# The rotation's swapped rows by transfers within SBUF, the mask by VectorE, and all rows of x loaded at once

## The chip, the cores and the metric

One core of a Trainium2 chip runs the kernel. It has TensorE (PE, matrix products, with PEld its weight loads), VectorE (DVE), ScalarE (ACT), GpSimd (POOL) and SyncE (SP, which issues most transfers). The engines work side by side and wait for each other by semaphores. The metric is the device time of one execution in microseconds: 2932.96 us, the median of three runs from 2931.4 to 2934.43.

## The reference

Ten stages over x of 512 positions by 1024 columns, all in float32. Two layers of a first block run (gated feed-forward, a mix of short convolution and gated causal attention over 8 heads, cross attention to a memory, feed-forward), then a differential attention layer, then a stick-breaking attention layer. Cut to what the change touches:

```
# mix: 8 heads of 64, causal
s = q @ k.T * scale + c_q - c_k;  p = softmax(where(kpos <= qpos, s, -inf));  y = p @ v

# diff: 8 heads, two maps each of 64; the first 16 of each 64 columns are rotated
t1, t2 = t[..., :8], t[..., 8:16]
rot = concat([t1 * cos - t2 * sin, t1 * sin + t2 * cos])
a = softmax(where(kpos <= qpos, q1 @ k1.T * scale, -inf)) - lam * softmax(where(..., q2 @ k2.T * scale, -inf))

# stick-breaking: 16 heads of 64
log_beta = log_sigmoid(z);  log_1mb = where(kpos < qpos, log_sigmoid(-z), 0)
a = where(kpos < qpos, exp(log_beta + cumsum_from_the_right(log_1mb) - log_1mb), 0)
```

## The kernel before

x stands transposed in SBUF: eight tiles of 128 columns by 512 positions. Every float32 operand is split into a high part (rounded to the type fp32r) and a low part, and a product is three PE products (L1498 to L1500). A weight unit of 128x1024 numbers is loaded by SP into one of three places of RAW; ACT makes its high part WH (`split`, L1848), DVE its low part WL (`low`, L2215), with four places for the parts. XH (ACT, L1863) and XL (DVE, L2225) are the parts of x. `Plan.lay` writes the order of the whole program down by hand. Each engine goes through that list and executes the kinds that it knows, so on one engine everything is in that order; `later` puts a step a number of ticks behind, where a tick is 256 columns of a main product, and `due` brings it forward.

*The opening.* Rows of x are the first four units: they go through RAW's three places, so the fourth waits for the first to be turned. PE turns each row (`xin`, L1516), DVE and ACT copy it to x. The gains, lambda and biases come by 29 small loads (`small`); `tables` turns them between the third row and the fourth. Splits begin after the fourth row, four at a time, and XH, XL and the squares follow (`post`). The squares are summed by POOL (L2745), and PE's `norm_a` (L1587) needs the sum after the first two chunks of products.

*Scores.* A head pair has four rows of 128 positions; a score (`ms` in mix, `ds` in diff, `bs` in sb) multiplies 128 positions of q with 128 to 512 of k for two heads at once, in halves of PE's rows (L1740). `pair_masks` then adds a matrix of 0 and -1e30 to the last 128 columns of each head by a product with the identity (L1745, L1746). In mix and diff DVE takes the maximum (L2374, L2562), ACT the exponentials (L1979, L2094). In sb ACT writes sigmoid(-z) to OM and sigmoid(z) to BE, DVE runs products of OM from the right (`bsc`, L2643), POOL multiplies the two (`bmul`, L2829). PE turns the result two rows later, three in sb (L1504), and DVE's low part of the turned row (`btl`, L2650) frees PE's banks. Each mix has 16 scores, diff and sb 32 each.

*The rotation.* For k and q of each of diff's 8 head pairs ACT squares (L2073) and copies scaled (`dsq`, L2078) into S; PE sums the squares (L1690), DVE turns the sums to means (L2529), POOL to inverse roots (L2809). PE multiplies S by a matrix that swaps rows 0 to 7 with rows 8 to 15 of each half (`drot`, L1696, plain float32, so two records each). POOL multiplies S by the cosines (L2815), DVE the swapped rows by the sines (L2541), and DVE adds them (L2547).

Of the kernel before, what the change touches and what calls it, by code (L numbers as in the profile page):

```python
# [108 lines left out]
class Plan:  # L109


    def __init__(self, a):
# [5 lines left out]
        self.splitting = False  # L118
# [62 lines left out]
    def plan_units(self):  # L181
        a = self.a
        for r in range(4):
            self.unit(("x", r), a["x"][0, r * 128:(r + 1) * 128, :].rearrange("p (k c) -> p k c", c=128), kind="x")
# [83 lines left out]
    def pump(self):  # L268

        moved = True  # L270
        while moved:
# [9 lines left out]
            if n < self.loads and self.splitting:  # L281
                if self.units[n][3] in ("x", "mem"):
# [93 lines left out]
    def lay(self):  # L376
# [45 lines left out]
    def ffn(self, s):  # L422
# [21 lines left out]
        self.norm_a(s)  # L444
        pend = self.stream(iter(()), 1)
        for c in range(1, NF // 2):
            g = self.mm(ch["g", c])
            if c == 1:
                for _ in range(8):
                    next(g)  # L450
                self.norm_b(s)
                self.add("barrier", (s,))
# [330 lines left out]
    def diff(self, s):  # L783
# [10 lines left out]
        def shape_up(w, t):  # L794
# [5 lines left out]
            self.later(10, "drot", k, "dr")  # L800
# [76 lines left out]
        self.add("mq", (s,), "mask")  # L877
# [161 lines left out]
    def stick(self, s):  # L1039
# [37 lines left out]
        def att(n0, n1):  # L1077

            for n in range(n0, n1):
# [14 lines left out]
                if n < 32:  # L1094
# [4 lines left out]
                    self.later(5, "bsc", (s, n), "fac")  # L1099
# [17 lines left out]
        self.add("mq", (s,), "mask", "zero")  # L1117
# [44 lines left out]
def program(nc, a, consts, out):  # L1162
    P = Plan(a)
    order, chunks, units = P.order, P.chunks, P.units
    with ExitStack() as ctx:
# [76 lines left out]
        ROT = AR[:, 21632:21760]  # L1242
        MASK = AR[:, 21504:21632]
        CB = [AF[:, i * T:i * T + T] for i in range(2)]
# [56 lines left out]

        def qk_gain(w):

            return QG if w == "q" else GB[:, 26:27]
# [41 lines left out]

        def x_row(r):

            return S[2 + r % 2].rearrange("p (i c) -> p i c", i=2)
# [3 lines left out]
        id_in, blk_in, dconst_in, gains_in, gains_pool = (semaphore(n) for n in ("id_in", "blk_in", "dconst_in", "gains_sp", "gains_pool"))  # L1353
# [7 lines left out]
        def gains_ready(on):  # L1361
            on.wait_ge(gains_in, 16 * (n_small - n_small // 3 - 1))
            on.wait_ge(gains_pool, 16 * (n_small // 3 + 1))
# [65 lines left out]
        def _(sp):  # L1429
# [3 lines left out]
            def load(n):  # L1433
                if n >= NRAW:
                    u = n - NRAW
                    key, _, _, kind = units[u]
                    if kind == "x":
                        on.wait_ge(*sg["xin"].at(key[1]))
                    elif kind == "mem":
# [5 lines left out]
            def setup():  # L1445
                sp.dma_start(AF[:, 0:256], consts[:, C_ID:C_ID + 256]).then_inc(id_in, 16)

            def setup2():
# [3 lines left out]
                for i, (dst, src) in enumerate(small()):  # L1452
                    if i % 3 != 1:
# [9 lines left out]
            def dconst(s):  # L1463
# [3 lines left out]
                sp.dma_start(AF[:, 1152:1280], consts[:, C_ROT:C_ROT + 128]).then_inc(dconst_in, 16)  # L1467
# [21 lines left out]
        def _(pe):  # L1489
# [29 lines left out]

            def tables():  # L1520
                gains_ready(on)
                pe.transpose(PS[7][:, 0:128], AF[:, 256:384], ID)
                pe.transpose(PS[7][:, 128:256], AF[:, 384:512], ID).then_inc(sg["tpe"].up())
                on.wait_ge(*sg["tlt"].at())
                pe.matmul(PS[7][:, 256:257], AF[0:1, 896:1024], LT[0:1, 0:1], start=True, stop=True).then_inc(sg["tlm"].up())
                on.wait_ge(*sg["lam"].at())
# [189 lines left out]
            def ds(s, n):  # L1716
                N = pair_scores(s, n)
                pair_masks(s, N).then_inc(sg["score"].up(s, n))
# [8 lines left out]
            def pair_scores(s, n):  # L1727
# [9 lines left out]
                for q, k in ((sl + 1, sl + 2), (sl, sl + 3), (sl, sl + 2)):  # L1737
                    for hh in range(2):
                        r = slice(64 * hh, 64 * hh + 64)
                        pe.matmul(PS[4 + hh][:, 0:N], QK[r, q, qs], QK[r, k, 0:N], start=q == sl + 1, stop=False)  # L1740
                return N

# [1121 lines left out]
```

## Time and profile before

| what | us |
|---|---|
| median of three runs | 2932.96 |
| the profiled execution | 2934.57 |
| its span, first to last instruction | 2932.6 |
| PE busy | 2873.5 (98%) |
| DVE busy | 1646.3 (56%) |
| ACT busy | 1092.7 (37%) |
| POOL busy | 391.6 (13%) |

Busy time says how long an engine had something under way; PE's products overlap, so a busy PE need not be at its peak. Names such as L1740 are lines of the kernel before. Where a view gives the clock, 1.00 is TensorE at 2.4 GHz and 0.50 at 1.2 GHz; a mean between them mixes both.

### The profile page before, as it was taken

The page shows a single profiled execution, that of the slowest core. Times are in us where ns is not written, and L with a number is a line of the kernel's source. Part 1 is how long each engine was busy: PE and PEld are TensorE (multiplying, and loading weights), DVE is VectorE, ACT ScalarE, POOL GpSimd, SP SyncE. Part 2 cuts the span into 40 slices and gives each one's busy share as a digit, 9 for nine tenths or more (in the row PEclk, how much of TensorE's full clock was granted, in tenths as well). Part 3 has the DMA queues.
Part 4 walks back from the last instruction along what each step waited for, and adds up shares of the span by engine and source line. Part 5 has one row for each costly group of instructions (what it writes and reads, how often), then busy time and mean ns, then how long its engine had stood idle before and what let it go on. Part 6 is the DMA issues. An engine that isn't in the chain of part 4 may idle for free.

```text
span 2932.6 us, 35223 instructions
## 1 busy us (share of the span) xinstructions
PE 2873.5 (98%) x14464; PEld 2386.4 (81%) x14464; DVE 1646.3 (56%) x2299; ACT 1092.7 (37%) x1700; POOL 391.6 (13%) x262
## 2 busy tenths in 40 slices
PE   7999999999999999999999999999999999999998
PEld 6888888888888888888887889888888777678777
DVE  5554346675455533655246675554533666667884
ACT  4332234454332322323234454422323444444542
POOL 2000111220100001000011220100001321144430
PEclk8999999999999999999999999999999999999999
DMA  3332332233233233232323233233223212122221
GB/s 126 100 101 90 97 88 72 65 122 108 83 97 101 90 101 97 94 100 83 108 75 89 65 107 117 82 107 101 94 94 94 65 59 60 48 81 65 61 70 51
DMA packets 301359, 257.16 MB, mean 88 GB/s; under 512 B 10871, under 2 KB 299536, under 8 KB 301200
## 3 DMA queue, kind: packets, MB, share of 16 engines
q1 hardware_dynamic: 300880, 254.90, 27.9%
q8 instruction: 114, 1.87, 0.3%
q14 instruction: 45, 0.37, 0.0%
q0 software_dynamic: 320, 0.03, 0.0%
HBM read 252.79 MB, written 2.10 MB: 87 GB/s over the span
## 4 chain that ended last, share of the span: by engine, by line
PE 89%; DVE 6%; issue 2%; ACT 2%; POOL 1%; SPq 0%; DMA 0%; POOLq 0%; ACTq 0%; DVEq 0%
PE PS L1498 27%; PE PS L1500 27%; PE PS L1499 27%; PE PS L1740 2%; PE PS L1504 2%; DVE WL L2215 2%; PE PS L1745 1%; DVE AF L2643 1%; PE PS L1696 1%; PE PS L1587 1%; PE PS L1787 0%; PE PS L1786 0%; DVE AR L2650 0%; POOL SC L2753 0%; PE PS L1746 0%
## 5 line engine op out<-in xcount | busy, mean ns | idle before, releaser
L2215 DVE TENSOR_TENSOR WL<-RAW,WH 128x1024 fp32r<-128x1024 f32 x480 | 618.9, 1296 | 570.1 <-ACT WH L1848 569.8
L1498 PE MATMUL PS<-XH,WL 128*128 128x512 f32 x2256 | 899.5, 399 | 9.0 <-issue 9.0
L1500 PE MATMUL PS<-XH,WH 128*128 128x512 f32 x2256 | 881.7, 391 | 0.0
L1499 PE MATMUL PS<-XL,WH 128*128 128x512 f32 x2256 | 880.8, 390 | 0.0
L1848 ACT ACTIVATE WH<-RAW 128x1024 fp32r<-128x1024 f32 x448 | 465.5, 1044 | 1022.7 <-PE PS L1500 1010.0
L1498 PEld LDWEIGHTS PS<-XH,WL 128*128 128x128 f32 x2256 | 425.5, 189 | 91.7 <-issue 9.9
L1500 PEld LDWEIGHTS PS<-XH,WH 128*128 128x128 f32 x2256 | 424.4, 188 | 91.2
L1499 PEld LDWEIGHTS PS<-XL,WH 128*128 128x128 f32 x2256 | 425.6, 189 | 81.2 <-issue 0.5
L1498 PE MATMUL PS<-AR,WL 128*128 128x512 f32 (+1 forms) x1216 | 465.0, 382 | 5.7 <-DVE AR L2431 3.0
L1500 PE MATMUL PS<-AR,WH 128*128 128x512 f32 (+1 forms) x1216 | 460.6, 379 | 0.0
L1499 PE MATMUL PS<-AR,WH 128*128 128x512 f32 (+1 forms) x1216 | 460.4, 379 | 0.0
L2745 POOL TENSOR_TENSOR SC<-SC 128x512 f32<-128x512 f32 x70 | 119.3, 1704 | 1627.4 <-ACT SC L1872 1622.8
L1498 PEld LDWEIGHTS PS<-AR,WL 128*128 128x128 f32 x1216 | 229.3, 189 | 49.4 <-issue 7.2
L1500 PEld LDWEIGHTS PS<-AR,WH 128*128 128x128 f32 x1216 | 229.1, 188 | 43.2
L1499 PEld LDWEIGHTS PS<-AR,WH 128*128 128x128 f32 x1216 | 229.4, 189 | 40.9
L1498 PE MATMUL PS<-WH,XL 128*128 128x256 f32 x384 | 113.9, 297 | 0.0
L1500 PE MATMUL PS<-WH,XH 128*128 128x256 f32 x384 | 108.6, 283 | 0.0
L1499 PE MATMUL PS<-WL,XH 128*128 128x256 f32 x384 | 108.6, 283 | 0.0
L2284 DVE TENSOR_TENSOR AF<-PS,RB 128x512 f32<-128x512 f32 x88 | 60.4, 687 | 85.5 <-PE PS L1500 85.5
L2297 DVE TENSOR_TENSOR AR<-AF,AR 128x512 fp32r<-128x512 f32 x88 | 60.9, 693 | 61.4 <-ACT AR L1909 61.4
L2278 DVE TENSOR_TENSOR SC<-PS,RB 128x512 f32<-128x512 f32 x88 | 60.1, 687 | 62.9 <-PE PS L1500 45.0
L1909 ACT ACTIVATE AR<-AF 128x512 fp32r<-128x512 f32 x88 | 55.4, 629 | 98.5 <-DVE AF L2292 98.5
(253 smaller groups left out, 3073.5 us busy)
## 6 DMA issues: line engine op xcount, KB each, us to landing
RAW<-in_w_ffn_gu_dram SPq DMA_DIRECT2D x176, 512.0 KB, 3.5
RAW<-in_w_ffn_down_dram SPq DMA_DIRECT2D x80, 512.0 KB, 3.4
RAW<-in_w_mix_in_dram SPq DMA_DIRECT2D x48, 512.0 KB, 3.9
RAW<-in_w_xkv_dram SPq DMA_DIRECT2D x32, 512.0 KB, 3.4
RAW<-in_a_w_in_dram SPq DMA_DIRECT2D x32, 512.0 KB, 3.9
RAW<-in_w_mix_out_dram SPq DMA_DIRECT2D x16, 512.0 KB, 3.5
RAW<-in_w_xq_dram SPq DMA_DIRECT2D x16, 512.0 KB, 4.4
RAW<-in_w_xo_dram SPq DMA_DIRECT2D x16, 512.0 KB, 3.5
```

Of the source, the lines that this page charges most:

```text
L1498: pe.matmul(o, ll, rh, start=start, stop=False, skip_group_check=skip)
L1499: pe.matmul(o, lh, rl, start=False, stop=False, skip_group_check=skip)
L1500: return pe.matmul(o, lh, rh, start=False, stop=stop, skip_group_check=skip)
L1504: t = pe.transpose(PS[b][:, i * 128:(i + 1) * 128], src[:, i * 128:(i + 1) * 128], ID)
L1740: pe.matmul(PS[4 + hh][:, 0:N], QK[r, q, qs], QK[r, k, 0:N], start=q == sl + 1, stop=False)
L1848: act.activation(h, src, ACT.Copy).then_inc(sg["wh"].up(n))
L1909: act.activation(AH[:, f, :], AF[:, (f % 2) * T:(f % 2) * T + T], ACT.Copy).then_inc(sg["fh"].up(s, f))
L2215: dve.tensor_tensor(l, raw_slot(n), F(h), ALU.subtract).then_inc(sg["wl"].up(n))
L2278: dve.tensor_tensor(S[f % 2], PS[C.banks[f % 2]][:, :], RB[:, :], ALU.mult).then_inc(sg["fs"].up(s, f))
L2284: dve.tensor_tensor(w, PS[C.banks[f % 2]][:, :], RB[:, :], ALU.mult).then_inc(sg["fu"].up(s, f))
L2297: dve.tensor_tensor(AL[:, f, :], AF[:, (f % 2) * T:(f % 2) * T + T], F(AH[:, f, :]), ALU.subtract).then_inc(sg["fl"].up(s, f))
L2745: pool.tensor_tensor(S[5], S[5], square_of(m), ALU.add).then_inc(sg["acc"].up(s, m))
```

## The change

Three parts. The four rows of x are loaded at once to places of their own, the weights start in RAW at once, the first 16 gains come first and alone, and the tables are made behind the first norm. The mask is no product any more: DVE adds it to the scores in PSUM in mix and diff, and in sb the scan takes 1 where a position is masked (`GONE`) and a product with 0 or 1 (`LEFT`) clears the masked part of BE. And the swapped rows of the rotation are four transfers of 8x512 within SBUF, issued by ACT, into one buffer that k and q take in turn.

```diff
@@ lay
         for i in range(3):
             self.add("xin", (i,), "xin", "xv", "xa")
-            self.raw_done(("x", i))
-        self.add("tables", (), "tls", "tlx", "tlt", "tpe", "tlm", "lam")
+            if i == 1:
+                self.add("gains", (), "gpe", "gains")
+        self.splitting, self.most = True, 1
+        self.pump()
         self.add("xin", (3,), "xin", "xv", "xa")
-        self.splitting = True
-        self.raw_done(("x", 3))
-        self.post(0, range(KT))
+        for ms in (range(4), range(4, KT)):
+            self.most = 1 + ms[0] // 4
+            self.pump()
+            self.ready(ms[0] // 4)
+            for m in ms:
+                self.add("xh", (0, m), "xh")
+            for m in ms:
+                self.add("xl", (0, m), "xl")
+        self.most = None
+        self.pump()
+        for m in range(KT):
+            self.add("sq", (0, m), "sq", *(("acc",) if m else ()))
@@ shape_up
-            self.later(10, "drot", k, "dr")
+            self.later(3, "swap", k, "dr")
@@ SP
             def setup():
-                sp.dma_start(AF[:, 0:256], consts[:, C_ID:C_ID + 256]).then_inc(id_in, 16)
+                sp.dma_start(AF[:, 0:128], consts[:, C_ID:C_ID + 128]).then_inc(id_in, 16)
+                for r in range(4):
+                    sp.dma_start(in_row(r), a["x"][0, r * 128:(r + 1) * 128, :]).then_inc(row_in[r], 16)
@@ PE
-            def drot(w, t):
-                on.wait_ge(*sg["mask"].at(STAGES.index("diff")))
-                on.wait_ge(*sg["dm"].at(w, t))
-                pe.matmul(d_bank(w, t), F(ROT), S["qk".index(w)], start=True, stop=True).then_inc(sg["dr"].up(w, t))
...
-            def pair_masks(s, N):
-                on.wait_ge(*sg["mask"].at(s))
-                pe.matmul(PS[4][:, N - 128:N], IDR[:, :], MASK, start=False, stop=True)
-                return pe.matmul(PS[5][:, N - 128:N], IDR[:, :], MASK, start=False, stop=True)
@@ ACT
+            def swap(w, t):
+                z, done = S["qk".index(w)], sg["dr"].up(w, t)
+                if t or w == "q":
+                    on.wait_ge(*sg["dsn"].at(*(("k", t) if w == "q" else ("q", t - 1))))
+                else:
+                    on.wait_ge(*sg["zero"].at(STAGES.index("diff")))
+                on.wait_ge(*sg["dg"].at(w, t))
+                for b in (0, 64):
+                    act.dma_start(F(SWAP[b:b + 8, :]), z[b + 8:b + 16, :]).then_inc(done, 16)
+                    act.dma_start(F(SWAP[b + 8:b + 16, :]), z[b:b + 8, :]).then_inc(done, 16)
@@ DVE, ms and ds
+                on.wait_ge(*sg["mask"].at(s))
+                d = PSUM[:, 4:6, N - 128:N]
+                dve.tensor_tensor(d, d, F(MASK).unsqueeze(1).to_broadcast([128, 2, 128]), ALU.add).then_inc(me.up())
+                on.wait_ge(*me.last())
@@ DVE, dsin
-                on.wait_ge(*sg["dr"].at(w, t))
-                on.wait_ge(dconst_in, 48)
-                dve.tensor_tensor(z, z, SIN, ALU.mult).then_inc(sg["dsn"].up(w, t))
+                on.wait_ge(*swapped(w, t))
+                on.wait_ge(*sg["dm"].at(w, t))
+                on.wait_ge(dconst_in, 32)
+                dve.tensor_tensor(z, F(SWAP), SIN, ALU.mult).then_inc(sg["dsn"].up(w, t))
@@ DVE, bsc
                     c = OM[n % 2][:, hh, T - N:T][:, ::-1]
-                    t = dve.tensor_tensor_scan(c, c, ONE.to_broadcast([128, N]), 1.0, ALU.mult, ALU.mult)
+                    t = dve.tensor_tensor_scan(c, c, F(GONE[:, T - N:T])[:, ::-1], 1.0, ALU.mult, ALU.max)
                 t.then_inc(sg["fac"].up(s, n))
+                on.wait_ge(*sg["sbe"].at(s, n))
+                d = BE[n % 3][:, :, T - 128:T]
+                dve.tensor_tensor(d, d, F(LEFT).unsqueeze(1).to_broadcast([128, 2, 128]), ALU.mult).then_inc(sg["bel"].up(s, n))
@@ POOL, dsin
-                on.wait_ge(*sg["dr"].at(w, t))
+                on.wait_ge(*swapped(w, t))
@@ POOL, bmul
-                on.wait_ge(*sg["sbe"].at(s, n))
+                on.wait_ge(*sg["bel"].at(s, n))
```

ACT at the start of the program, before (X is x, WH a weight unit's high part, XH that of x, SC<-X a square):

```order
L1822 ACTIVATE IDR<-AF 128x128
L1827 ACTIVATE X<-PS 128x4x128 x3
L1832 ACTIVATE SM<-SM 1x2
L1827 ACTIVATE X<-PS 128x4x128
L1848 ACTIVATE WH<-RAW 128x1024 x4
L1863 ACTIVATE XH<-X,GA 128x512 x8
L1872 ACTIVATE SC<-X 128x512 x8
```

The same place after (lines are those of the changed kernel):

```order
L1852 ACTIVATE X<-PS 128x4x128 x3
L1872 ACTIVATE WH<-RAW 128x1024
L1852 ACTIVATE X<-PS 128x4x128
L1888 ACTIVATE XH<-X,GA 128x512 x4
L1872 ACTIVATE WH<-RAW 128x1024
L1888 ACTIVATE XH<-X,GA 128x512 x4
L1872 ACTIVATE WH<-RAW 128x1024 x2
L1897 ACTIVATE SC<-X 128x512 x8
```

Of four splits ahead of the first XH one is left, and the tables' exponential (SM<-SM) is gone from between the rows.

ACT in diff after, around the copies of k and then of q of the second head pair (SC<-PS are the squares and the scaled copies, AR<-SC the high part of k, the DMA rows the swap):

```order
L2097 ACTIVATE SC<-PS 128x512
L2102 ACTIVATE SC<-PS,GB 128x512
L2112 DMA AR<-SC 8x512
L2113 DMA AR<-SC 8x512
L2112 DMA AR<-SC 8x512
L2113 DMA AR<-SC 8x512
L2129 ACTIVATE AF,SM<-PS,SM 128x384 x2
L2139 ACTIVATE AR<-PS 128x2x128
L1872 ACTIVATE WH<-RAW 128x1024
L2129 ACTIVATE AF,SM<-PS,SM 128x512 x2
L2097 ACTIVATE SC<-PS 128x512
L2102 ACTIVATE SC<-PS,SM 128x512
```

The swap of k stands right behind its scaled copy, ahead of the next exponentials (L2129); that of q stands behind the high part of k, which follows the last row shown. Nothing else moved there.

DVE in sb before, around a row of 512 keys (the scan prints as SCALAR_TENSOR_TENSOR AF<-AF; WL is a weight unit's low part, AR<-PS,AR of 128x2x256 the copy that frees PE's banks):

```order
L2643 SCALAR_TENSOR_TENSOR AF<-AF,SM 128x512 x2
L2657 TENSOR_TENSOR AF<-PS,RB 128x512
L2662 TENSOR_TENSOR AF<-AF,PS 128x512
L2215 TENSOR_TENSOR WL<-RAW,WH 128x1024
L2650 TENSOR_TENSOR AR<-PS,AR 128x2x256
```

And after:

```order
L2701 SCALAR_TENSOR_TENSOR AF<-AF,AR 128x512 x2
L2705 TENSOR_TENSOR SC<-SC,AR 128x2x128
L2718 TENSOR_TENSOR AF<-PS,RB 128x512
L2723 TENSOR_TENSOR AF<-AF,PS 128x512
L2255 TENSOR_TENSOR WL<-RAW,WH 128x1024
L2711 TENSOR_TENSOR AR<-PS,AR 128x2x256
```

The product with `LEFT` (SC<-SC,AR) stands behind each pair of scans, ahead of the weights and the copy.

## Rows read from the trace of the kernel before

**Rows 1.** The page, parts 1 and 4: busy time, and the chain by engine.
```profile
PE 2873.5 (98%) x14464; PEld 2386.4 (81%) x14464; DVE 1646.3 (56%) x2299; ACT 1092.7 (37%) x1700; POOL 391.6 (13%) x262
...
PE 89%; DVE 6%; issue 2%; ACT 2%; POOL 1%; SPq 0%; DMA 0%; POOLq 0%; ACTq 0%; DVEq 0%
```

**Rows 2.** Stages: us, busy time (instructions) by engine, PE clock, DMA share, GB/s.
```profile
422.00:566.00 144.00, 143.86 (x798) 116.71 (x797) 100.04 (x174) 66.68 (x134) 24.52 (x19) 1.00 0.28 81
...
2284.00:2541.00 257.00, 247.91 (x1427) 197.18 (x1427) 175.97 (x366) 114.22 (x246) 55.02 (x40) 0.98 0.19 58
2541.00:2886.00 345.00, 328.97 (x1853) 269.03 (x1853) 255.73 (x324) 159.99 (x251) 136.40 (x74) 0.99 0.22 65
```

**Rows 3.** Timeline of the opening: start, duration (us), instruction, idle time before it.
```profile
1.19 1.37 SPq L1443 DMA_DIRECT2D RAW<-in_x_dram  x3
...
5.13 4.29 PE L1516 MATMUL PS<-IDR,RAW 128*128 128x128 f32 x24 [5.13 <-DMA RAW<-in_x_dram]
...
18.37 1.22 DVE L2215 TENSOR_TENSOR WL<-RAW,WH 128x1024 fp32r<-128x1024 f32 x1 [0.88 <-ACT WH L1848]
...
24.12 4.99 ACT L1863 ACTIVATE XH<-X,GA 128x512 fp32r<-128x512 f32 x8
...
25.71 0.76 PE L1498 MATMUL PS<-XH,WL 128*128 128x512 f32 x1 [9.02 <-issue]
...
30.31 11.52 POOL L2745 TENSOR_TENSOR SC<-SC 128x512 f32<-128x512 f32 x7 [23.63 <-ACT SC L1872]
```

**Rows 4.** SP's load of the third row of x, issue to landing.
```profile
DMA to landing us min/median/max: 5.8/5.8/5.8
```

**Rows 5.** Timeline of PE behind a score in diff.
```profile
2307.27 0.33 PE L1745 MATMUL PS<-AR,IDR 128*128 128x128 f32 x1
...
2307.55 0.44 PE L1498 MATMUL PS<-XH,WL 128*128 128x512 f32 x1
2307.83 0.40 PE L1499 MATMUL PS<-XL,WH 128*128 128x512 f32 x1
2308.06 0.39 PE L1500 MATMUL PS<-XH,WH 128*128 128x512 f32 x1
```

**Rows 6.** Groups by form: busy us, mean ns, idle before, releaser.
```profile
L2650 DVE TENSOR_TENSOR AR<-PS,AR 128x256 fp32r<-128x256 f32 x16 | 6.8, 423 | 1.3 <-ACT AR L2144 1.0
```

**Rows 7.** The chain that ended last, in time: the rotation's product.
```profile
2376.01 0.86 PE PS L1696 x2
...
2490.96 0.99 PE PS L1696 x2
```

**Rows 8.** PE's waits in diff: us in total, times, longest.
```profile
PE PS L1696 <- DVE SM L2529: 4.4, 5, 1.0
```

**Rows 9.** Two short stretches of diff, columns as in rows 2.
```profile
2329.00:2332.40 3.40, 2.82 (x5) 1.50 (x5) 1.23 (x3) 0.00 (x0) 2.14 (x2) 0.53 0.33 116
2431.40:2434.80 3.40, 3.38 (x7) 2.02 (x8) 2.64 (x7) 0.94 (x2) 2.92 (x2) 0.53 0.37 110
```

**Rows 10.** Timeline of one rotation in diff.
```profile
2343.10 0.70 ACT L2078 ACTIVATE SC<-PS,GB 128x512 f32<-128x512 f32 x1
...
2348.33 1.28 POOL L2815 TENSOR_TENSOR SC<-SC,AF 128x512 f32<-128x512 f32 x1
...
2350.66 0.69 DVE L2541 TENSOR_TENSOR PS<-PS,AF 128x512 f32<-128x512 f32 x1
```

**Rows 11.** DMA issues of the opening: KB each, us to landing.
```profile
AF<-in_consts_dram SPq DMA_DIRECT2D x1, 128.0 KB, 2.1
...
SM<-in_consts_dram SPq DMA_DIRECT2D x1, 4.0 KB, 5.8
```

**Rows 12.** PE's waits in sb: us in total, times, longest.
```profile
PE PS L1504 <- DVE AR L2650: 7.0, 5, 1.8
```

**Rows 13.** Timeline of sb: POOL's product and DVE's low part beside it.
```profile
2788.40 2.38 POOL L2829 TENSOR_TENSOR SC<-SC,AF 128x1024 f32<-128x1024 f32 x1 [13.58 <-DVE AF L2643]
2788.82 3.05 DVE L2215 TENSOR_TENSOR WL<-RAW,WH 128x1024 fp32r<-128x1024 f32 x1
```

More of the change, by code:

```diff
@@ L280, in pump @@
             n = self.splits
-            if n < self.loads and self.splitting:
-                if self.units[n][3] in ("x", "mem"):
+            if n < self.loads and self.splitting and (self.most is None or n < self.most):
+                if self.units[n][3] == "mem":
                     self.splits += 1
@@ L444, in ffn @@
         self.norm_a(s)
+        if s == 0:
+            self.add("tables", (), "tls", "tlx", "tlt", "tpe")
         pend = self.stream(iter(()), 1)
@@ L451, in ffn @@
                 self.norm_b(s)
+                if s == 0:
+                    self.add("lam", (), "tlm", "lam")
                 self.add("barrier", (s,))
@@ L876, in diff @@
         self.add("norm2a", (s,), "na2", "ms2", "pw2", "ep2", "rcol2")
-        self.add("mq", (s,), "mask")
+        self.add("mq", (s,), "mask", "zero")
         for w, b in (("k", bk), ("q", bq)):
@@ L1116, in stick @@
         self.add("barrier", (s,))
-        self.add("mq", (s,), "mask", "zero")
+        self.add("mq", (s,), "mask", "zero", "tri")
         for w, t in (("q", 0), ("k", 0), ("q", 1)):
@@ L1352, in program @@
         raw_in = [semaphore(f"raw{i}") for i in range(NRAW)]
-        id_in, blk_in, dconst_in, gains_in, gains_pool = (semaphore(n) for n in ("id_in", "blk_in", "dconst_in", "gains_sp", "gains_pool"))
+        row_in = [semaphore(f"row{i}") for i in range(4)]
+        id_in, blk_in, dconst_in, gains_in, gains_pool, first_in = (
+            semaphore(n) for n in ("id_in", "blk_in", "dconst_in", "gains_sp", "gains_pool", "first_in"))
         shape_in = semaphore("shape")
@@ L1725, in dt, with pair_scores @@
                 free[6] = [sg["pl"].at(s, n)]
-            def pair_scores(s, n):
+            def pair_scores(s, n, last=True):
                 t, i = divmod(n, 4)
@@ L1739, in pair_scores @@
                         r = slice(64 * hh, 64 * hh + 64)
-                        pe.matmul(PS[4 + hh][:, 0:N], QK[r, q, qs], QK[r, k, 0:N], start=q == sl + 1, stop=False)
-                return N
-            def pair_masks(s, N):
-                on.wait_ge(*sg["mask"].at(s))
-                pe.matmul(PS[4][:, N - 128:N], IDR[:, :], MASK, start=False, stop=True)
-                return pe.matmul(PS[5][:, N - 128:N], IDR[:, :], MASK, start=False, stop=True)
+                        w = pe.matmul(PS[4 + hh][:, 0:N], QK[r, q, qs], QK[r, k, 0:N], start=q == sl + 1, stop=last and q == sl and k == sl + 2)
+                return w
             def bs(s, n):
-                N = pair_scores(s, n)
-                pair_masks(s, N).then_inc(sg["score"].up(s, n))
+                pair_scores(s, n).then_inc(sg["score"].up(s, n))
                 free[4] = free[5] = [sg["sbe"].at(s, n)]
             def ms(s, n):
-                N = pair_scores(s, n)
+                pair_scores(s, n, False)
+                N = 128 * (n % 4 + 1)
                 on.wait_ge(*sg["mask"].at(s))
@@ L1759, in ms @@
                     r = slice(64 * hh, 64 * hh + 40)
[L1760 to L1761 removed]
+                    w = pe.matmul(PS[4 + hh][:, 0:N], EH[r, h:h + 1].to_broadcast([40, 128]), NC[r, 0:N], start=False, stop=True)
+                w.then_inc(sg["score"].up(s, n))
                 free[4] = free[5] = [sg["exps"].at(s, n)]
@@ L2560, in ds @@
                 m = slice(2 * (n % 2), 2 * (n % 2) + 2)
+                N = 128 * (i + 1)
                 on.wait_ge(*sg["score"].at(s, n))
-                dve.reduce_max(MX, PSUM[:, 4:6, 0:128 * (i + 1)], AX).then_inc(me.up())
+                on.wait_ge(*sg["mask"].at(s))
+                d = PSUM[:, 4:6, N - 128:N]
+                dve.tensor_tensor(d, d, F(MASK).unsqueeze(1).to_broadcast([128, 2, 128]), ALU.add).then_inc(me.up())
+                on.wait_ge(*me.last())
+                dve.reduce_max(MX, PSUM[:, 4:6, 0:N], AX).then_inc(me.up())
                 on.wait_ge(*me.last())
```

90 lines of the change are left out of this document (54 added, 36 removed).

## The prediction

> **What bounds the kernel now.** I read the page first. TensorE (PE) is busy 98% of the span, and the chain that ended last lies on it for 89% [rows 1]. So an instruction taken off PE is worth its time wherever PE does not wait. The stage table comes next. In the first gated attention (mix_0, 422 to 566 us) PE is busy 143.86 of 144 us beside a VectorE (DVE) at 100.04. In the differential stage (2284 to 2541) it is busy 247.91 of 257, and in the stick-breaking stage (2541 to 2886) 328.97 of 345, with DVE at 176 and 256 [rows 2]. A saving in the first goes to the end almost whole; in the last two it may meet DVE. The opening is the other loss. PE turns three rows of x from 5.13, yet its first weight product starts at 25.71 [rows 3].
>
> **The opening.** Before, the fourth row of x and the weights wait for a place in RAW and for the constants' tables. ACT then splits four weight units ahead of the eight XH, which start only at 24.12 [rows 3]. After, four rows of x and three weight units are issued at once, one split stands ahead of XH, and the tables come behind the first norm. The first load wakes PE at 5.13. The third, issued near 2.1 (three issues in 1.37 us), lands 5.8 later, at 7.9 [rows 3, 4]. That is 1.4 us a load, so the fourth row lands near 9.3 and the first weights near 10.7. PE turns the fourth row while it waits for those weights. Then ACT's split, a pass over as many elements as DVE's low part, takes some 1.1 (to 11.8) and the low part 1.22 (to 13.0), beside ACT's last copy of x and first XH. One XL, of half as many elements, 0.65 and 0.2 of handing over put the first product at 13.9: 11.8 us earlier [rows 3]. Next in line is the sum of squares. POOL ends it 16.1 us after the first product now (30.31 + 11.52). After, ACT comes to the squares 6.6 us behind the first product (seven XH of 0.62, an eighth of 4.99, and three splits, from 13.0) instead of 3.3, so it ends 19.4 behind. PE needs it after 96 products at 0.23 [rows 5], 22 us. So it is hidden by some 3 us. SP's small loads move behind the first three weight loads, and none is needed before that norm. Bounds: 9.5 (loads at 2 us each) to 13.
>
> **The mask off PE.** One score's two mask products start at 2307.27, and the next product at 2307.55: 0.28 us a score [rows 5]. There are 96 scores, 16 in each mix, 32 in diff and 32 in sb, so 9.0 us for each third. In mix and diff DVE instead adds the mask in PSUM over 128x256. Its nearest row, one PSUM and one SBUF operand of that size, is 0.42 us [rows 6]; with the wait on itself some 0.5. The score is released 0.28 earlier, so the softmax is 0.2 us later a row. In mix DVE is idle 44 of 144 us and probabilities are turned two rows later, so this hides, but for the tail of each mix: 9.0 less 1.0 is 8.0. Bounds 6 to 9.
>
> **The rotation off PE.** In the chain the product's two records hold PE 0.86 to 0.99 us where it does not wait [rows 7]; 16 times 0.93 is 14.9. PE also waits 4.4 us for its mean squares (DVE L2529) ahead of it [rows 8]. That wait goes, but DVE is then late for the next thing PE asks of it, so I count half, 2.2. Beside two of these waits the granted clock is at its lower level, 1.2 GHz: a mean of 0.53 from 2329.0 to 2332.4 and from 2431.4 to 2434.8 [rows 9], where PE works at half speed, 1.7 us lost each. I count one of the two as gone: 1.7.
>
> In its place ACT issues four transfers behind the scaled copy. At 2343.10 + 0.70 that copy ends. POOL takes the product with the cosine at 2348.33 and DVE the one with the sine at 2350.66 [rows 10]. No row shows a transfer within SBUF. An issue takes 0.46 on SP [rows 3], so four are 1.8 us, to 2345.6. A 128 KB constant alone landed in 2.1 us, a 4 KB one behind the rows of x in 5.8 [rows 11]. I take 2.1, since diff moves little (DMA share 0.19 [rows 2]): 2347.7, in time by 0.6 for POOL and 2.9 for DVE. The other end, 5.8, makes POOL 3 us late. ACT spends 16 x 1.8 = 29 us of its 143 idle. Queued behind a swap on ACT are the exponentials of the next row, which have two rows of slack. A swap of q also waits for the sine product of k, but the next thing ACT has to do there (the high part of k) comes behind that product anyway.
>
> DVE pays here. The sine product now has two SBUF operands (it had PSUM), and it starts when POOL's cosine product does, since both wait for the same transfers. DVE's low part, two SBUF operands too, takes 1.22 us alone [rows 3] and 3.05 beside a POOL product [rows 13]. The Trainium skill names the cause (GPSIMD Engine Reference, 1. Specifications): POOL shares its SBUF interfaces with VectorE, with contention for DVE instructions that have two SBUF inputs. The trace agrees. By that rule the masked add in PSUM costs no more than its row and only the other two new products stretch, as I have it; the worst of it is the third rival. I charge 16 x 0.7 for the sine and 32 x 0.2 for the mask, 18 us of lateness. DVE is idle a third of the stage, so a quarter of it reaches PE: 4.5. Diff: 9.0 + 14.9 + 2.2 + 1.7 - 4.5 = 23.3. Bounds: 12 (the lateness reaches PE whole and the clock stays) to 33 (all waits and both stretches go, nothing is late).
>
> **Stick-breaking.** The scan takes the mask as its second operand, over the same elements: no change; a second operand that slows it would show in its rows. A new product of 128x256 (0.42 [rows 6]) stands behind the two scans, and POOL's product waits for it. Queued behind it on DVE are low parts of weights and the copy of the turned row, which frees PE's banks: PE waits for that copy five times, up to 1.8 us, 7.0 in all [rows 12]. There is one such place for each of eight head pairs. Each grows by the 0.42 and by PE's earlier arrival (two or three scores of 0.28, 0.7): 1.1 x 8 = 9.0, and the 9.0 of the masks is spent. Sum 0. Bounds: +9 (all hidden) to -14 (at each place the product is also stretched by 1.8, as the low part in [rows 13]).
>
> **Sum.** 11.8 + 8.0 + 23.3 + 0 = 43.1 us. The profiled execution took 2934.57 (span 2932.6 and 2.0 around it) and the median is 1.6 below that: 2932.96 - 43.1 = 2890.
>
> **Rivals.** *PE stays the bound everywhere.* All of the masks (27), the opening, and the rotation with its waits and slow stretches (24): 63 us, 2870. For it: PE at 98%. Against: the waits for DVE at the end [rows 12]. Chance 0.13.
>
> *DVE becomes the bound in the last two stages*: the products over two SBUF tensors stretch beside POOL, PE stands for them, and more stretches run at the lower clock. Diff gives 12, sb takes 12, the rest is as above: 20 us, 2913. For it: [rows 12, 13]. Against: idle DVE of 81 and 89 us in the two stages [rows 2]. Chance 0.2.
>
> *The swap is late (slower).* The transfers land 5.8 us after issue, POOL and DVE stand 3 us for each, the score behind stands as long, and PE falls to the lower clock: 16 x (3.0 + 1.7) = 75 us against 43 gained, 2965. It decides from 2.7 us lost a swap. For it: [rows 11], and one swap buffer that k and q take in turn. Against: DVE's own use is 2.3 us behind POOL's [rows 10], and the DMA engines are mostly idle there. Chance 0.03.
>
> *The opening does not move*: seven loads in flight at once slow each other until weights come no earlier than now. Then 31 us, 2902. Against: the three rows of x came 1.4 us apart at full rate. Chance 0.04, inside the range.
>
> **How the numbers follow.** The forecast has 0.6, with a range of its own of 2880 to 2901: some 7 us each way for diff and sb and 2 for the opening. A range of 2873 to 2908 takes in the upper half of the first rival and a third of the second; below and above it some 0.2 is left out. Every case but the late swap is faster. What a measurement of this kernel can tell from no change is about 0.2%, 6 us. Faster 0.95, same 0.02, slower 0.03.
>
> **What would show it.** The first weight product near 14 us. No idle PE in the mixes beyond their tails. In diff, ACT's transfers landing about 2 us after issue, POOL's cosine product no later against its copy than now, few waits longer than 1 us, and at most one of the two stretches at the lower clock. In sb, waits of PE for DVE's copy of about 2.5 us each and the new product at 0.4, or 2 beside POOL. The forecast is wrong if ACT's issues hold up exponentials so that PE waits for ACT, if the sine product regularly takes 2 us, or if sb grows by more than 5 us.

## Result, and the profile after

The changed kernel takes 2911.86 us (median of 4 runs, 2909.33 to 2915.53) against 2933.69 for the kernel before on the same chip: ratio 0.9927, interval 0.9915 to 0.9939. That is 21.8 us faster. The forecast was 2890 with a range down from 2908, so half of the gain it expected isn't there.

The head of the page of the changed kernel, and the engine shares of its chain (before: [rows 1]):

```profile
span 2909.2 us, 34967 instructions
PE 2843.3 (98%) x14241; PEld 2363.5 (81%) x14241; DVE 1676.3 (58%) x2400; ACT 1092.2 (38%) x1699; POOL 397.3 (14%) x263
PE 82%; DVE 10%; ACT 3%; issue 3%; POOL 2%; DMA 1%; ACTq 0%; SPq 0%; POOLq 0%; DVEq 0%
```

PE is as full as before, but 10% of the chain now lies on DVE (6% before). To see where the time went, I cut the trace of one execution of every kernel at the same products of the weights. A row of the table is one kernel, a column the us from one such cut to the next; diff runs from its first q product of the weights to the body of sb, sb's part from there almost to the end. In brackets, how much of it ran at the lower granted clock, of which up to half is lost. The last column is the median time. The kernels under the first two are the experiments.

| kernel | first product | mix_0 | mix_1 | diff | sb's part | time |
|---|---|---|---|---|---|---|
| before | 25.7 | 192.8 | 218.6 | 302.1 (10.2) | 352.3 (10.2) | 2933.7 |
| changed | 14.8 | 191.0 | 216.4 | 290.4 (13.7) | 354.7 (13.7) | 2911.9 |
| rot_pe | 14.5 | 190.0 | 217.9 (3.4) | 305.4 (13.7) | 356.7 (17.1) | 2927.6 |
| mask_diff_pe | 13.8 | 189.9 | 217.9 (3.4) | 286.1 (10.2) | 353.8 (10.2) | 2906.7 |
| mask_sb_pe | 13.9 | 189.9 | 216.3 | 292.6 (17.1) | 350.6 (6.8) | 2907.8 |
| masks_pe_late | 13.9 | 189.9 | 217.9 (3.4) | 283.9 (6.8) | 353.2 (10.2) | 2902.1 |
| no_mask_late | 14.5 | 190.0 | 219.6 (6.8) | 281.6 (13.7) | 348.2 (6.8) | 2896.2 |
| extra_left_pool | 14.3 | 189.9 | 216.3 | 290.3 (10.2) | 349.6 (13.7) | 2904.4 |
| left_pool_diff_pe | 13.9 | 190.0 | 218.0 (3.4) | 285.9 (10.2) | 345.3 (3.4) | 2899.1 |
| mask_mix_pe | 14.5 | 192.8 | 218.6 | 287.2 (13.7) | 347.8 (10.2) | 2906.4 |
| extra_mix_twice | 14.0 | 189.9 | 216.7 | 323.5 (44.4) | 346.6 (6.8) | 2934.8 |
| swap_pool | 14.0 | 189.9 | 216.4 | 288.5 (13.7) | 351.4 (3.4) | 2903.6 |
| swap_sp | 14.4 | 190.0 | 216.3 | 314.0 (37.5) | 353.8 (10.2) | 2930.3 |

The brackets show the grain of the columns diff and sb's part: left_pool_diff_pe and masks_pe_late run the same instructions through diff and differ by 2.0 us there, one stretch at the lower clock more or less.

Read by stage, the change gave 10.9 us at the first product (10.2 after it has run in), 1.8 and 2.2 in the mixes and 11.8 in diff, and lost 2.4 in sb: 23.6, against 23.4 between the two spans. In mix_0 nine other kernels with the same instructions there take 189.9 to 190.0, so some 1.0 of the changed kernel's 191.0 belongs to this one execution (a wait of 0.8 of L1525 for DVE's L2693, which mask_diff_pe, mask_sb_pe and swap_sp don't have).

**The opening.** The timeline of the changed kernel (start, duration, engine, line; before: [rows 3]):

```profile
5.22 3.68 PE L1543 MATMUL PS<-IDR,AF 128*128 128x128 f32 x16 [5.22 <-DMA AF<-in_x_dram]
11.50 1.05 ACT L1872 ACTIVATE WH<-RAW 128x1024 fp32r<-128x1024 f32 x1
12.58 1.23 DVE L2255 TENSOR_TENSOR WL<-RAW,WH 128x1024 fp32r<-128x1024 f32 x1
13.16 2.56 ACT L1888 ACTIVATE XH<-X,GA 128x512 fp32r<-128x512 f32 x4
14.77 0.77 PE L1525 MATMUL PS<-XH,WL 128*128 128x512 f32 x1 [2.92 <-DVE XL L2265]
15.33 0.63 PE L1526 MATMUL PS<-XL,WH 128*128 128x512 f32 x1
18.01 0.40 PE L1527 MATMUL PS<-XH,WH 128*128 128x512 f32 x1
```

The order of steps is the one forecast, each a little later: the first XH waits for ACT's last copy of x (12.45 to 13.04). The first products take 0.63 instead of 0.40 at a granted clock of 0.50 (1.2 GHz), after PE had stood 2.9 us; before, they took 0.63 too, after 9.0. What lies between 10.9 and 10.2 is something else: the products of the constants' tables (L1556, L1557 and L1561), which now stand among those of the weights and cost PE 0.2 at 38.8 us and 0.5 at 45.1.

**The last two stages**, in this and the next fence by the stretches of the table (span; busy us of each engine with instructions; granted clock, DMA share, GB/s). First the kernel before, then the changed one:

```profile
2271.71:2573.85 302.14, 288.75 (x1681) 231.00 (x1679) 202.29 (x419) 135.74 (x289) 67.09 (x48) 0.98 0.19 56
2573.85:2926.15 352.30, 338.11 (x1887) 278.44 (x1885) 248.75 (x293) 152.72 (x227) 135.39 (x73) 0.99 0.22 66
```

```profile
2257.62:2547.98 290.36, 270.49 (x1585) 220.60 (x1584) 211.36 (x452) 134.57 (x288) 73.26 (x48) 0.98 0.22 62
2547.98:2902.68 354.70, 333.00 (x1822) 272.77 (x1821) 260.77 (x328) 153.92 (x227) 135.39 (x73) 0.98 0.22 66
```

PE was freed of 18 us of work in diff, but its idle time grew from 13.4 to 19.9; in sb it was freed of 5 and idles 7.5 more. Whom PE waits for in the changed kernel (us in total, times, longest), in diff, then in sb (before: [rows 8, 12]):

```profile
PE PS L1726 <- ACT SC L2102: 6.0, 5, 3.1
PE PS L1525 <- DVE SC L2599: 3.5, 1, 3.5
PE PS L1770 <- DVE AR L2608: 2.7, 3, 2.3
...
PE PS L1531 <- DVE AR L2711: 14.0, 7, 2.9
```

The waits for the mean squares are gone; others of the same kind stand in their place, and the wait for the low part of the turned rows in sb has about doubled (7.6 over the same stretch before).

**The swap.** The timeline of two swaps in the changed kernel, issues on ACT's queue, then who uses them:

```profile
2282.15 0.63 ACTq L2112 DMA_DIRECT2D AR<-SC  x1
2284.13 0.63 ACTq L2113 DMA_DIRECT2D AR<-SC  x1
2286.12 0.70 DVE L2593 TENSOR_TENSOR PS<-AR,AF 128x512 f32<-128x512 f32 x1 [0.58 <-DMA AR<-SC]
2286.17 1.80 POOL L2875 TENSOR_TENSOR SC<-SC,AF 128x512 f32<-128x512 f32 x1 [2.21 <-DMA AR<-SC]
...
2303.53 0.63 ACTq L2113 DMA_DIRECT2D AR<-SC  x1
2307.64 0.70 DVE L2593 TENSOR_TENSOR PS<-AR,AF 128x512 f32<-128x512 f32 x1 [0.91 <-DMA AR<-SC]
```

The four issues hold ACT 2.6 us (1.8 forecast), 42 us in all. Where DVE stands for the rows, which it does at 9 of the 16 swaps, they are there 2.0 to 4.1 us after the start of the last issue: 4.0 to 6.6 us after the first, where 3.9 was forecast. The sine product itself takes 0.70, as before.

One thing eased. DVE copies the means behind GpSimd's power, and before, GpSimd's cosine product started just ahead of that copy. Now the cosine product comes later, with the swapped rows. The copy before, then in the changed kernel (min, median and max in ns):

```profile
L2535 DVE COPY SC<-SM x8: 418/1501/1505, 2294.6 to 2524.0; 128x512 f32<-128x512 f32 x8
```

```profile
L2586 DVE COPY SC<-SM x8: 414/428/1510, 2280.5 to 2499.2; 128x512 f32<-128x512 f32 x8
```

It took 1.50 seven times before, and twice in the changed kernel: 5.4 us of DVE's time given back. How much of that reaches PE, no run separates.

### The profile page after: what moved, and what is told of

Read it like the earlier page. It is cut to its first block, busy times and chain, and to the rows that moved or that the text cites. A ratio compares the mean times of both kernels' runs of the same rounds, so it can differ in the third digit from the quotient of the medians.

```text
span 2909.2 us, 34967 instructions
## 1 busy us (share of the span) xinstructions
PE 2843.3 (98%) x14241; PEld 2363.5 (81%) x14241; DVE 1676.3 (58%) x2400; ACT 1092.2 (38%) x1699; POOL 397.3 (14%) x263
## 4 chain that ended last, share of the span: by engine, by line
PE 82%; DVE 10%; ACT 3%; issue 3%; POOL 2%; DMA 1%; ACTq 0%; SPq 0%; POOLq 0%; DVEq 0%
PE PS L1525 26%; PE PS L1527 25%; PE PS L1526 25%; DVE WL L2255 3%; PE PS L1531 2%; PE PS L1770 1%; DVE AF L2701 1%; DVE SM L2619 1%; ACT AF L2129 0%; PE PS L1623 0%; PE PS L1812 0%; PE PS L1811 0%; DVE AR L2711 0%; ACT WH L1872 0%; POOL SM L2869 0%
## 5 line engine op out<-in xcount | busy, mean ns | idle before, releaser
L1525 PE MATMUL PS<-XH,WL 128*128 128x512 f32 x2256 | 904.4, 401 | 2.9 <-DVE XL L2265 2.9
L1525 PEld LDWEIGHTS PS<-XH,WL 128*128 128x128 f32 x2256 | 425.8, 189 | 101.5 <-issue 12.7
L1525 PE MATMUL PS<-AR,WL 128*128 128x512 f32 (+1 forms) x1216 | 465.3, 383 | 7.3 <-DVE SC L2599 3.5
L1525 PEld LDWEIGHTS PS<-AR,WL 128*128 128x128 f32 x1216 | 229.4, 189 | 52.0 <-issue 9.2
L1525 PE MATMUL PS<-WH,XL 128*128 128x256 f32 x384 | 113.3, 295 | 0.8 <-DVE AR L2693 0.8
```

What stands on the lines that cost most here:

```text
L1525: pe.matmul(o, ll, rh, start=start, stop=False, skip_group_check=skip)
```

## Experiments

**Which part of diff is it?** Two kernels undo one part each, so that diff is known with the masks and the rotation on PE or off it in all four combinations.

rot_pe:

```diff
-            self.later(3, "swap", k, "dr")
+            self.later(10, "drot", k, "dr")
+                pe.matmul(d_bank(w, t), F(ROT), S["qk".index(w)], start=True, stop=True).then_inc(sg["dr"].up(w, t))
-                dve.tensor_tensor(z, F(SWAP), SIN, ALU.mult)
+                dve.tensor_tensor(z, z, SIN, ALU.mult)
```

> The changed kernel with one part undone: in diff the rotation is TensorE's product again, masks and opening as changed. Theory (the swap's own path is what ate the gain in diff: 2.6 us of issues on ACT and some 3.4 us of landing for each, DVE standing 11.8 us for it): 16 products of 0.81 us come back on PE (+12.9), PE's other waits in the stretch from the first q weight product of diff to the start of sb's body fall from 19.6 to about 13: that stretch goes from 290.4 to about 297 us, the time from 2911.9 to about 2918. Rival (DVE is late because of the 32 masked additions, the swap is innocent): the waits stay, 303 us, about 2925.

mask_diff_pe (ds, on TensorE and VectorE):

```diff
-                pair_scores(s, n).then_inc(sg["score"].up(s, n))
+                pair_scores(s, n, False)
+                pair_masks(s, 128 * (n % 4 + 1)).then_inc(sg["score"].up(s, n))
-                dve.tensor_tensor(d, d, F(MASK).unsqueeze(1).to_broadcast([128, 2, 128]), ALU.add).then_inc(me.up())
```

> The changed kernel with one part undone: in diff the two mask products are on TensorE again and VectorE adds no mask there; the swap stays. Theory (the swap is the cause): 32 x 0.225 = 7.2 us come back on PE and the waits stay: the stretch of diff goes from 290.4 to about 297.5, the time to about 2919. Rival (32 additions of 0.42 us, 13.5 us of DVE, are what PE waits for): the waits fall by 6, diff 291.5, about 2913.

Measured: rot_pe 2927.57 us, ratio to before 0.9976 (0.9967 to 0.9986), diff 305.4; mask_diff_pe 2906.69, 0.9909 (0.9892 to 0.9925), diff 286.1. My theory fell in both, and the direction of its rival stood; in mask_diff_pe diff is 5.4 under even the rival's 291.5. The swap is worth 305.4 - 290.4 = 15.1 us with the masks on DVE and 302.1 - 286.1 = 16.1 with them on PE, late transfers and all, with equal time at the lower clock within each pair. Taking the masks off PE costs 3.3 us (302.1 to 305.4) or 4.3 (286.1 to 290.4); up to 1.7 of either is one more stretch at the lower clock.

The reason shows in DVE's waits. Here is who DVE waited for in diff, at the first instruction on a new score; one line each of before, mask_diff_pe, rot_pe and the changed kernel, in that order:

```profile
DVE SM L2562 <- PE PS L1746: 25.1, 22, 2.4
```

```profile
DVE SM L2621 <- PE PS L1777: 12.1, 17, 1.8
```

```profile
DVE PS L2621 <- PE PS L1777: 17.1, 15, 2.2
```

```profile
DVE PS L2617 <- PE PS L1770: 6.0, 8, 1.5
```

Before, DVE stood ready at 22 of 32 scores; in the changed kernel it does at 8. That was the slack to be spent, 25 us and not the 81 us of idle DVE. The swap alone used 13.0 of it (25.1 to 12.1, the masks on PE in both kernels), the masked additions alone 8.0 (25.1 to 17.1), and 13.5 us of additions on top of the swap were more than it had left.

**What makes the masked addition dear, its place in the chain or DVE's time?** no_mask_late leaves the causal mask out of both stages, on either engine. extra_left_pool keeps it on PE in diff and gives DVE an operation of the same size that nothing waits for; in sb it moves the new product to GpSimd.

```diff
 # no_mask_late: in ds, bsc
-                dve.tensor_tensor(d, d, F(MASK).unsqueeze(1).to_broadcast([128, 2, 128]), ALU.add).then_inc(me.up())
-                    t = dve.tensor_tensor_scan(c, c, F(GONE[:, T - N:T])[:, ::-1], 1.0, ALU.mult, ALU.max)
-                dve.tensor_tensor(d, d, F(LEFT).unsqueeze(1).to_broadcast([128, 2, 128]), ALU.mult).then_inc(sg["bel"].up(s, n))
+                    t = dve.tensor_tensor_scan(c, c, ONE.to_broadcast([128, N]), 1.0, ALU.mult, ALU.mult)
 # extra_left_pool: masks of diff as in mask_diff_pe, behind the bias in ds; bmul on GpSimd
+                dve.tensor_tensor(MORE, wide, wide, ALU.max)
-                dve.tensor_tensor(d, d, F(LEFT).unsqueeze(1).to_broadcast([128, 2, 128]), ALU.mult).then_inc(sg["bel"].up(s, n))
+                pool.tensor_tensor(d, d, F(LEFT).unsqueeze(1).to_broadcast([128, 2, 128]), ALU.mult).then_inc(sg["bel"].up(s, n))
```

> The changed kernel without any causal mask in diff and sb, on TensorE or VectorE (the output is another then); in sb the scan reads its constant of ones. Theory (VectorE's added instructions make the waits): without them PE keeps what the masks cost it, 7.0 us in each stage: diff 286.1 - 7.0 = 279, sb's part 350.6 - 7.0 = 343.6. Rival (PE runs ahead and meets the same chain of DVE, ACT and POOL; the masks on PE only filled time it would wait): 286 and 350.6, with the waits up by 7 each.

> Two stages, two questions. Diff: masks on TensorE as before, and VectorE does one more 128x256 operation a score, behind the bias of the exponential and not ahead of it, so that it lies in no score's chain (its result is not used). If the length of a score's chain is what the masked addition costs, diff stays at 286; if VectorE's load and its queue are, diff is 289 to 290. Sb: masks as changed, but the 128x256 product is POOL's. If that product behind the scans is what makes sb late, sb's part goes from 354.7 to some 347 to 348; if POOL's longer product takes its place in the chain it stays at 353 to 355.

Measured in diff (one execution each): 281.6 without masks, 290.4 with DVE's additions and as long at the lower clock, so 32 x 0.42 = 13.5 us on DVE reached PE as 8.8. The operation that nothing waits for, whose row is

```profile
L2630 DVE TENSOR_TENSOR AR<-AR x32: 415/418/421, 2293.5 to 2538.5; 128x256 fp32r<-128x256 f32 x32
```

costs 290.3 against the 285.9 and 286.1 of the two kernels with the same masks and the same time at the lower clock: 4.2 to 4.4 of its 13.4 (3.1 to 6.4 against all four with those masks). So about half of the 8.8 is DVE's queue, without any place in a chain. Its cost shows up at other lines of DVE (PE's waits in diff of extra_left_pool):

```profile
PE PS L1772 <- DVE AR L2615: 4.0, 3, 1.5
PE PS L1526 <- DVE SC L2606: 3.1, 1, 3.1
PE PS L1532 <- DVE SC L2663: 3.1, 3, 1.4
```

And the masks on PE, which take 8.8 us of starts, cost diff 2.3 to 5.6 over none at all; with half of each kernel's time at the lower clock taken off, 5.6 to 6.2. In sb the run without masks takes 348.2, where the theory had 343.6: PE still waits 10.6 us there for DVE's low part of the turned rows.

**Sb.** mask_sb_pe gives sb its mask products back:

```diff
+                pair_masks(s, 128 * (n % 4 + 1)).then_inc(sg["score"].up(s, n))
-                    t = dve.tensor_tensor_scan(c, c, F(GONE[:, T - N:T])[:, ::-1], 1.0, ALU.mult, ALU.max)
+                    t = dve.tensor_tensor_scan(c, c, ONE.to_broadcast([128, N]), 1.0, ALU.mult, ALU.mult)
-                dve.tensor_tensor(d, d, F(LEFT).unsqueeze(1).to_broadcast([128, 2, 128]), ALU.mult).then_inc(sg["bel"].up(s, n))
```

> The changed kernel with one part undone: in sb the mask products are on TensorE again, the scan reads its constant of ones and the 128x256 product behind it is gone. Theory (in sb each burst of PE's waits grew by what DVE's new products take): 7.2 us come back on PE, PE's waits for the low part of the turned rows fall from 14.0 to about 7.6, one stretch at half clock goes: the part from sb's body to the end from 354.7 to about 352.3, the time 2909.5. Rival (the waits grew because PE arrives earlier, not because of the new products): waits fall all the same but no more than the 7.2 that PE spends: no difference, 2911.9. Second rival (the new products are hidden): +7, 2919.

2907.77 us, 0.9909 (0.9894 to 0.9924), sb's part 350.6: the theory's way, and 1.7 beyond its 352.3. Of the 4.1 against the changed kernel up to 3.4 is time at the lower clock. PE's wait for the turned rows in sb, in mask_sb_pe, then in extra_left_pool (only the product moved to GpSimd, masks still off PE):

```profile
PE PS L1531 <- DVE AR L2709: 7.4, 6, 1.8
```

```profile
PE PS L1532 <- DVE AR L2714: 8.7, 5, 2.5
```

It is the 128x256 product on DVE that doubled the wait. With it on GpSimd sb's part is 349.6, 5.1 under the changed kernel with as much time at the lower clock.

**Better versions.** masks_pe_late has both late stages' masks on PE (the two edits above together); left_pool_diff_pe has diff's on PE and sb's product on GpSimd.

> Opening, masks of the two mixes and swap as changed, but the masks of diff and of sb on TensorE again. Theory (the two stages' losses are apart and both come from VectorE's masks): diff 286.1 and sb's part 350.6 as in the runs that undid one of them, the time 2911.9 - 4.3 - 4.1 = about 2903.5, better than both kernels. Rival (they are one loss: what diff gives back, sb takes): about 2907.

> Opening, masks of the two mixes and swap as changed; the masks of diff on TensorE again; in sb the masks as changed but the 128x256 product on GpSimd. Theory (an addition on VectorE costs PE in diff and sb about half of its time, one on GpSimd in sb nothing): diff 284 to 286, sb's part 349.6 as in the run with the extra operation, the time 2904.4 - 5 = about 2899, under the 2902.05 of the kernel with both masks on TensorE. Rival (the two are the same within what half-clock stretches move): 2902.

Measured: 2902.05, ratio 0.9891 (0.9876 to 0.9905), and 2899.12, 0.9887 (0.9870 to 0.9903). Both beat both kernels: the intervals lie below that of the changed kernel. The intervals of the two overlap; the median and sb's part (345.3 against 353.2, up to 3.4 of it by the clock) speak for the second. GpSimd takes longer for the product (0.92 us median, DVE 0.40), but nothing of PE's is queued behind it.

**Is a mask on VectorE dear everywhere?** mask_mix_pe takes left_pool_diff_pe and puts the masks of the mixes back on PE. extra_mix_twice takes it and adds, in the mixes, the operation that cost diff some 4 us, and in diff a second set of transfers to each swap.

```diff
 # mask_mix_pe, in ms
+                pair_masks(s, N).then_inc(sg["score"].up(s, n))
-                dve.tensor_tensor(d, d, F(MASK).unsqueeze(1).to_broadcast([128, 2, 128]), ALU.add).then_inc(me.up())
 # extra_mix_twice, in ms, then in swap
+                dve.tensor_tensor(MORE, wide, wide, ALU.max)
-                    act.dma_start(F(SWAP[b:b + 8, :]), z[b + 8:b + 16, :]).then_inc(done, 16)
-                    act.dma_start(F(SWAP[b + 8:b + 16, :]), z[b:b + 8, :]).then_inc(done, 16)
+                    for o in (16, 0):
+                        act.dma_start(F(SWAP[b + o:b + o + 8, :]), z[b + 8:b + 16, :]).then_inc(done, 16)
+                        act.dma_start(F(SWAP[b + o + 8:b + o + 16, :]), z[b:b + 8, :]).then_inc(done, 16)
```

> The same with the masks of the two mixes on TensorE again. Theory (in the mixes VectorE has slack and PE keeps the masks' price but for the tails): the two stretches of the mixes go from 189.9 and 216.3 back to about 192.8 and 218.6, 4.5 to 5 us in all, the time about 2904. Rival (what the mixes gained came with the opening, by its shift of the weights' loads): 189.9 and 216.3 stay, 2899.

> The same with two things added in stages of their own. In the mixes VectorE does one more 128x256 operation a score behind the bias of the exponential, as in the run that cost diff 4 to 6 us. Theory (there DVE has slack): 190 and 216.5, within 1 us; if VectorE's time reaches PE everywhere alike, 3 us more in each mix. In diff each swap is eight transfers instead of four (four of them into rows that meet a sine of zero), so ACT is held 5.3 us instead of 2.6 and the sine's product comes 2.6 later. Theory (what the swap lies beside covers its lateness): diff grows by less than 5 us; rival (the swap stands in PE's path, 16 times): 16 x 2.6 = 40 us, diff about 325.

mask_mix_pe: 2906.40, 0.9902 (0.9887 to 0.9916), mixes at 192.8 and 218.6. Against 190.0 and 218.0 (216.3 without its stretch at the lower clock), the masks off PE are worth 2.8 and 2.3 there. The extra operation costs the mixes 0.0 and 0.4 us: DVE has real slack in them. In diff the doubled swap costs 323.5 - 285.9 = 37.6 us, 2.4 for each swap, up to 17 of them by 34 us more at the lower clock. Here I expected under 5 and was wrong. PE's waits in diff of extra_mix_twice, then DVE's:

```profile
PE PS L1624 <- ACT SC L2153: 11.5, 6, 3.3
PE PS L1772 <- ACT AF L2137: 3.9, 5, 1.2
...
DVE SM L2639 <- ACT AF L2137: 38.3, 27, 4.0
```

ACT holds the exponentials (L2137) behind its issues. The first 42 us of issues fit beside its work (swap_pool, below); the next 42 go to the end almost whole. How that splits between the held exponentials and the later rows, this run doesn't show.

**Another engine for the issues.** swap_sp lets SyncE issue the transfers of the changed kernel, swap_pool GpSimd those of masks_pe_late.

```diff
-                    act.dma_start(F(SWAP[b:b + 8, :]), z[b + 8:b + 16, :]).then_inc(done, 16)
+                    sp.dma_start(F(SWAP[b:b + 8, :]), z[b + 8:b + 16, :]).then_inc(done, 16)     # swap_sp, both lines
+                    pool.dma_start(F(SWAP[b:b + 8, :]), z[b + 8:b + 16, :]).then_inc(done, 16)   # swap_pool, both lines
```

> The changed kernel with the four transfers of each swap issued by SyncE instead of ScalarE, at the same place of the order. Theory (issues hold ACT 2.6 us a swap, 42 us, and so make its exponentials and its copies of q and k late): PE's 6.0 us of waits for ACT's copies in diff fall to about 2, and one stretch at half clock with them: diff from 290.4 to about 286, the time about 2907. Rival (the landing alone decides, whoever issues): 290, 2912. Second rival (SyncE waits for the copy with the weights' loads queued behind it, and only three places for raw weights): PE waits for weights, over 1 us a swap, diff over 305, above 2925.

> As the kernel with the masks of diff and sb on TensorE again, and the four transfers of each swap issued by GpSimd, which has its cosine product behind them anyway. If the 42 us of issues on ACT cost PE time (its two waits of 3.6 us for ACT's copies), diff goes from 286 to about 283, the time to 2900. Rival (GpSimd's queue is slower to issue and to land: 0.5 us an issue in the opening, and its landing not shown here; POOL's own products get late): diff 290 to 300, the time 2907 to 2917.

swap_sp: 2930.32, 0.9986 (0.9976 to 0.9995), diff 314.0. The theory failed. The rival that names SyncE's queue has the right size by another way: PE waits for no weight, the swap does. DVE's wait for the swap in diff of swap_sp, then in the changed kernel:

```profile
DVE PS L2593 <- DMA AR<-SC: 32.3, 16, 3.8
```

```profile
DVE PS L2593 <- DMA AR<-SC: 11.8, 9, 2.7
```

All 16 sine products stand for their rows there. SyncE starts to issue 3.8 us after the scaled copy on average, ACT 1.0; in diff SyncE's queue stands 258 us for low parts of the weights, ahead of its loads. swap_pool: 2903.57, 0.9894 (0.9878 to 0.9911): the same as masks_pe_late within the intervals, diff 288.5, between theory (283) and rival (290). ACT's time as it is costs nothing that GpSimd would give back.

## Why the prediction was wrong, step by step

- **Opening**, 11.8 forecast, 10.9 at the first product and 10.2 kept: right, within its bounds. The last copy of x on ACT stood before the first XH, and the 0.7 between the two went to the products of the constants' tables, which the forecast put behind the first norm without a price.
- **The mask's price on PE**, 0.28 us a score. The two products do take 0.28 from start to start (8.83 for 32). But the weight product behind a score now starts 0.05 later than behind a mask (its first step 0.338 against 0.284, in the records), so 0.22 is left: 7.0 instead of 9.0 in a late stage, and 1.9 less in the two mixes.
- **Mixes**, 8.0 forecast, 4.0 in the profile (5.1 between mask_mix_pe and left_pool_diff_pe). 7.1 came off PE; the rest went to the tails, where 1.0 had been set for both. Direction and cover right, both sizes off.
- **Diff, the rotation**, 14.9 + 2.2 + 1.7, less 2.8 for a quarter of the sine's lateness: 16.0. Measured 15.1 and 16.1. Right as a sum, by wrong terms: the products took 12.9 of starts, issues and landings were longer than set, the sine product didn't stretch, DVE's copy of the means got faster, and the waits moved instead of going. That the sum is right is luck.
- **Diff, the masks: the step that failed.** 9.0 less 1.6 (a quarter of 32 x 0.2) was to be a gain of 7.4; it is a loss of 3.3 to 4.3. That alone is 11 to 12 of the 19.6 us by which the stages miss. I set PE's earlier release against DVE's 0.42 as if both lay in one chain, and took DVE's idle third as slack. But of that idle time only 25.1 stood just ahead of the mask, and the swap's own gain spent half of it. Of DVE's 13.5 us, 8.8 reached PE.
- **Stick-breaking**, 0 forecast, -2.4 measured: the burst was named at its place, and its growth (7.6 to 14.0) was less than the 9.0 set; the lower price on PE (7.0) and one more stretch at the lower clock (up to 1.7) make most of the difference. The scan's second operand cost nothing, as forecast: 1.20 us for 512 at its shortest, before and after.
- **Rivals.** "DVE becomes the bound in the last two stages" had 2913 and diff at 12: near the result, for another reason (where the prediction speaks of stretched products, its "third rival" can only be this one). The sine product didn't stretch in diff, and sb took 2.4, not 12. "PE stays the bound" is refuted by the waits; the late swap did not happen with four transfers, and does with eight. The opening moved by 10.9.

Not settled: how DVE's cost in diff splits between the chain of a score and its queue. The extra operation shows about half for the queue, but stretches at the lower clock move diff by 2 us between kernels with the same instructions there.

## What to carry to other kernels

Before moving work onto an engine, don't count its idle share: look at whom it waits for at the very instruction ahead of which the new work stands, and how often. 25.1 us at 22 of 32 scores was the budget there, and every other edit that makes the waited-for engine faster draws on the same budget. An operation of 0.42 us a score that nothing waits for cost next to nothing in the mixes and a third of its time in diff; the masked addition, ahead of the maximum, cost two thirds of its time in diff; and the product of sb, moved to an engine with nothing of PE's behind it, gave 5 us back. So one edit over several stages is priced and placed for each.

## What the hardware showed that I had not expected

The sine product reads two SBUF operands beside GpSimd's cosine product and was not stretched: 0.70 us in all 16. In 13 of them it starts 0.04 to 0.19 us ahead, and GpSimd's product, 1.29 to 1.30 us alone, takes 1.63 to 1.81 instead (the fence on the swap). What DVE does next can pay for that: an operation on x (L2296) that took 0.75 behind the first sine product took 1.79 behind the second.

```profile
2286.73 1.79 DVE L2296 SCALAR_TENSOR_TENSOR X<-X,GA,RB 128x512 f32<-128x512 f32 x1
```

Where GpSimd starts first, it is the other way round. One sine product of extra_mix_twice, GpSimd and then DVE:

```profile
2315.03 1.39 POOL L2878 TENSOR_TENSOR SC<-SC,AF 128x512 f32<-128x512 f32 x1 [3.17 <-DMA AR<-SC]
2315.18 1.79 DVE L2603 TENSOR_TENSOR PS<-AR,AF 128x512 f32<-128x512 f32 x1
```

And DVE, then GpSimd, in the changed kernel's sb:

```profile
2656.17 4.29 DVE L2701 TENSOR_TENSOR_SCAN AF<-AF,AR 128x512 f32<-128x512 f32 x2
2661.29 3.11 DVE L2255 TENSOR_TENSOR WL<-RAW,WH 128x1024 fp32r<-128x1024 f32 x1
...
2656.56 2.81 POOL L2783 TENSOR_TENSOR RAW<-RAW,GA 128x1024 f32<-128x1024 f32 x1
2660.92 2.41 POOL L2889 TENSOR_TENSOR SC<-SC,AF 128x1024 f32<-128x1024 f32 x1 [1.54 <-DVE SC L2705]
```

GpSimd's product ends at 2663.33; DVE's low part ends 1.07 later, at 2664.40, nearly as if it had begun with that end (it takes 1.22 alone). The scans above read the same way: the second ends 1.09 after GpSimd's product beside it, and one takes 1.20 alone. So the two don't slow each other; they take turns, and the loser is late by what is left of the winner. The Trainium skill (SBUF — State Buffer, SBUF: two separate sides) says so: the shared pair of ports is an exclusive lock for the whole instruction, and whoever starts first has it. This trace agrees (3.11 for 1.22), and it makes the start order, beside the operand kinds, what a forecast has to work out.

A wait of PE also costs after its end. In the changed kernel, the stretch before a wait for DVE, the wait, and the stretch behind it (columns as above):

```profile
2506.00:2512.00 6.00, 6.00 (x36) 4.52 (x34) 5.90 (x13) 2.32 (x6) 1.82 (x2) 1.00 0.32 98
2512.00:2515.70 3.70, 0.26 (x2) 0.00 (x0) 3.54 (x7) 1.26 (x3) 1.41 (x1) 1.00 0.01 2
2516.00:2519.20 3.20, 3.20 (x11) 2.46 (x11) 2.28 (x6) 2.29 (x5) 0.00 (x0) 0.53 0.00 0
```

PE stands 3.5 us with the clock granted in full, and then works at 1.2 GHz, 0.53 of the full 2.4, over the next 3.2: some 1.5 us more lost behind the same wait.
